# A hybrid decoder layer on eight cores: the projection units of the memory key steps are dealt to other stages, and the last norm's root moves from VectorE to ScalarE

## The chip, the cores and the metric

The kernel runs on the eight cores of one Trainium2 chip. Each core works on 64 of the 512 tokens; no core talks to another, and each reads the whole stream of weights for itself. The metric is the device time in microseconds (us) of the slowest core. Engines are named as in the profile: PE (TensorE), ACT (ScalarE), DVE (VectorE), POOL (GpSimd), SP (SyncE, which here only issues DMAs).

## The reference

One layer with three gated mixers, float32, 512 tokens of width 2048:

```python
h = RMSNorm_pre(x);  z = h @ W_in            # one projection, columns shared by all branches
A: retention, 8 heads, chunks of 128, decay, GroupNorm per head, SiLU gate
B: indexer scores -> top 128 keys per token -> softmax with ALiBi, 8 heads, SiLU gate
C: cross-attention into 256 memory tokens (RMSNorm(mem) @ W_kv), 4 heads, SiLU gate
merged = sum_b sigmoid(g_b) * (y_b @ W_up_b);  out = merged @ W_o
x = x + out * rsqrt(mean(out * out) + 1e-6) * post_norm_w
```

## The kernel before

**Work.** Keys and values are not computed for all tokens. A query is multiplied into the key weights, and the product with all tokens of x (or mem); the weighted sums of x are multiplied with the value weights. So each weight tile is used once per core, against the core's own 64 tokens. The tiles come in one stream of 396 units of 128 x 1024 floats (512 KB), in the order in which they are used. A *projection unit* (`group_unit`, line 934: two matmul instructions, four records in the trace) multiplies one tile with the core's own rows; `absorb_keys` (952) and `value_products` (1075) use the tiles of the key and value weights, and the kinds `xT` and `mT` bring x and mem themselves.

**Stream and ring.** SP issues the stream in pairs of units (line 606, 1 MB a pair) into a ring of 6 pairs, 12 units. A pair may be issued only when both units that held its place have been used (`used`, for `xT` and `mT` `lo_ready`): wait lines 596 to 600.

**Stages.** First the groups rq and iq of the projections; then 16 key steps of retention and 16 of the sparse branch (s = 0 to 31); the value steps of both (`U` 0 to 31, in pairs); 16 key steps of the memory branch (s = 32 to 47); its value steps; the up projections of memory, and last the 32 units of `out`. In a key step s PE runs the key unit into one PSUM bank, ACT copies it out (`kz`, line 757), PE turns it in step s + 1 (`T`, line 968), ACT and DVE write its two parts (`tr`, lines 767 and 1375), and PE multiplies it with all keys (`S`, lines 996 to 1003), for two steps at once after every second step. The next key unit waits until ACT has copied the bank out.

**The planner.** `make_schedule(backlog)` writes one list of items, which all engines follow. Its `catch_up(least, reserve)` puts projection units of the next group into the list: at least `least` of them, and more while the planner's clock of PE is more than `backlog` ahead of its clock of the stream's landing. `catch_up(1, reserve)` stands in every key step, 0 to 47. `even_schedule` raises `backlog` in steps of 0.25 until more than 4 units are left for the end, and takes the last value before: 3.25 in this kernel. The small matmuls (mean squares `sums`, line 1099; index keys `ik`, 1134; turns, 1084) share one bank and stand in the list too, some at a fixed number of units after their cause (`after`).

**The last norm.** After the 32 `out` units ACT sums the squares (`row_squares`, 831), PE adds them (`total`, 1236), and DVE computes the inverse root in `row_factors` (1581 to 1587): a seed by an integer shift and three Newton steps. Then DVE writes the output rows (1661), and SP stores them (622).

Of the kernel before, what the change touches and what calls it, by code (L numbers as in the profile page):

```python
# [25 lines left out]
P = 128  # L26
# [71 lines left out]
def make_schedule(backlog):  # L98
# [206 lines left out]
    for s in range(32, 48):  # L305
        key_step(s, 32)
        if s == 35:
            emit("sums", 0)
            after(2, "spread", 0)
        elif s in (43, 45):  # L310
            row_tile(32 + (s - 43) // 2)
        catch_up(1, reserve)
    last_key_steps(47)
    after(1, "softmax", M)
    after(2, "exps", M)
# [86 lines left out]
def build(nc, stream, own_rows, consts, norms, ikw, post_w, out):  # L402
    with ExitStack() as ctx:
# [64 lines left out]
        x_sum, _ = place("x_sum", [P, 2, SEQ])  # L468
        gn_4, _ = place("gn_4", [P, 4, 4])
        mark, _ = place("mark", [P, 2])  # L470
        twice, ident = cst[:, 0:P], cst[:, P + 4:]
        pos, pos_t, logg, nslope = [cst[:, P + n:P + n + 1] for n in range(4)]

# [52 lines left out]
            sem("misc_full"), sem("misc_free"), sem("pt_hi_done"), sem("pt_lo_done"), sem("relu_used"), sem("chosen"))  # L526
        gate_done, silu_done, up_done = sem("gate_done"), sem("silu_done"), sem("up_done")
        u_full, u_ready, y_ready = sem("u_full"), sem("u_ready"), sem("y_ready")
        weighed, row_sq, row_sum, final = sem("weighed"), sem("row_sq"), sem("row_sum"), sem("final")
        own_dve, own_pool = sem("own_dve"), sem("own_pool")  # L530

        def raw_place(u):
# [152 lines left out]
        def _(act):  # L685
# [142 lines left out]
            def row_squares(g):  # L828
# [2 lines left out]
                nc.scalar.activation(sq_out[:, :], ps[:, (ROWS_P + g) % 2, :], ACT.Square,  # L831
                                     accum_out=ssq[:, g:g + 1]).then_inc(row_sq, 1)

            def own_squares():
                act.wait_ge(small_in, 48)
                nc.scalar.activation(junk[:, :, :], x_again[:, :, :], ACT.Square,
                                     accum_out=r_own[:, 1:2]).then_inc(own_sq, 1)
# [7 lines left out]
            for it in SCHEDULE:  # L845
# [6 lines left out]
                if kind == "unit":  # L852
                    split(it[1])
                    if UNITS[it[1]] == ("out", 0, 15):
                        gains_spread()
                elif kind == "take":
                    if JOBS[it[1]][0] in TURNED:
                        take(it[1])
# [3 lines left out]
                elif kind == "spread":  # L862
                    if it[1]:
                        spread_factors_out(it)
                elif kind == "gate":
                    gate(it[1], it[2])
                elif kind == "keys out":
                    keys_out_of(it[1])
                elif kind == "tsplit":
                    keys_hi(it[1])  # L870
                elif kind == "xsplit":
                    rows_hi(it[1])
                elif kind == "usplit":
                    values_out(it[1])
                elif kind == "decay":
                    decays()
                elif kind == "exps":
                    exps(it[1])
                elif kind == "PT":
                    turned_weights_hi(it)  # L880
                elif kind == "idx":
                    index_relu(it[1])
                elif kind == "rows":
                    row_squares(it[1])

        @block.tensor
        def _(pe):
# [352 lines left out]
        def _(dve):  # L1240
# [336 lines left out]
            def row_factors():  # L1577

                a, y, u, z = [ssq[:, n:n + 1] for n in range(4, 8)]
                total = ps[:, MISC, 0:1]  # L1580
                st.also(V.tensor_scalar(z, total, -0.5 / D, -0.5 * EPS, ALU.mult, ALU.add))
                st.then(V.tensor_scalar(a, total, 1.0 / D, EPS, ALU.mult, ALU.add))
                st.then(V.tensor_scalar(u.bitcast(I32), a.bitcast(I32), 1, None, ALU.logical_shift_right))
                st.then(V.tensor_scalar(y.bitcast(I32), u.bitcast(I32), -1.0, RSQRT_SEED, ALU.mult, ALU.add))
                for _ in range(3):
                    st.then(V.tensor_scalar(u, y, y, z, ALU.mult, ALU.mult))
                    st.then(V.tensor_scalar(y, u, 1.5, y, ALU.add, ALU.mult))

            own_rows_weighed()

# [155 lines left out]
```

## Time and profile before

| what | us |
|---|---|
| three runs: lowest, median, highest | 649.1, 650.28, 669.15 |
| the profiled execution, its own time | 648.42 |
| its span, slowest core (core 7) | 646.6 |
| spans of the eight cores | 642.6 to 646.6 |
| PE busy on core 7 | 581.5 |
| DVE, ACT, POOL busy on core 7 | 171.8, 149.0, 67.7 |

The profiled execution's own time is 1.8 us above its span, which runs from the first to the last instruction. Where no core is named, a row is of core 7. A busy time of an engine says little by itself here: PE and the DMA engines are both busy for most of the span, and which of them others wait for changes from stage to stage.

### The profile page before, as it was taken

What the parts mean: (1) busy time and instruction counts of PE and PEld (TensorE: products, weight loads), DVE (VectorE), ACT (ScalarE), POOL (GpSimd) and SP (SyncE); (2) the same over time, 40 slices, a digit from 0 to 9 for tenths busy, and PEclk for the clock granted to TensorE, in tenths of its full rate; (3) what the DMA queues carried; (4) which work ended last, traced back from release to release, by engine and by line L of the source; (5) the groups of instructions that cost most, each with busy time, mean ns of one, the idle gap of its engine ahead of it and who ended that gap; (6) DMA issues with size and microseconds to landing.
All of it is one profiled execution on the core that took longest, in us unless ns stands there. A gap on an engine that the chain in (4) does not pass through costs nothing.

```text
span 646.6 us, 9781 instructions; the slowest of 8 cores (642.6 to 646.6 us)
## 1 busy us (share of the span) xinstructions
PE 581.5 (90%) x4064; PEld 345.2 (53%) x4064; DVE 171.8 (27%) x328; ACT 149.0 (23%) x254; POOL 67.7 (10%) x60
## 2 busy tenths in 40 slices
PE   4676998999999999999999999999899999966674
PEld 2123755655546667665567577677566467611111
DVE  2213422143449821233111003013222322021002
ACT  1115523113222222113212112044132232100010
POOL 1016420000000000001222000003200022000000
PEclk9877989999999999999999999999999999999999
DMA  8999997999999999999899999999999999999993
GB/s 262 339 342 340 340 311 235 331 332 339 340 334 341 331 338 326 342 318 340 278 333 343 316 336 341 341 339 342 334 333 340 343 338 335 337 336 343 343 338 129
DMA packets 29566, 210.13 MB, mean 325 GB/s; under 512 B 3409, under 2 KB 3537, under 8 KB 4305
## 3 DMA queue, kind: packets, MB, share of 16 engines
q1 hardware_dynamic: 29522, 209.50, 95.9%
q8 instruction: 33, 0.54, 0.3%
q14 instruction: 11, 0.09, 0.1%
HBM read 208.96 MB, written 0.52 MB: 324 GB/s over the span
## 4 chain that ended last, share of the span: by engine, by line
PE 67%; DMA 24%; DVE 5%; ACT 2%; POOL 1%; issue 1%; SPq 0%; DVEq 0%; ACTq 0%
PE ps L934 28%; DMA raw<-stream 24%; PE ps L1075 7%; PE ps L952 4%; PE ps L1054 4%; PE ps L1055 4%; PE ps L1056 4%; PE ps L996 3%; PE ps L998 3%; PE ps L997 3%; PE ps L968 3%; PE ps L1027 2%; PE ps L1134 1%; DVE top L1531 1%; DVE score L1533 1%
## 5 line engine op out<-in xcount | busy, mean ns | idle before, releaser
L934 PE MATMUL ps<-raw,own 128*64 128x512 f32 x832 | 206.1, 623 | 17.1 <-DMA raw<-stream 17.1
L934 PEld LDWEIGHTS ps<-raw,own 128*64 128x64 f32 x832 | 54.8, 141 | 106.3 <-issue 77.5
L642 POOL TENSOR_TENSOR x_sum<-both_x 128x512 f32<-128x512 f32 (+1 forms) x32 | 32.3, 1013 | 320.7 <-PE ps L1027 320.7
L952 PEld LDWEIGHTS ps<-raw,q 128*64 128x64 f32 x768 | 46.3, 142 | 35.1 <-issue 23.4
L1375 DVE SCALAR_TENSOR_TENSOR tr<-ps,nw,tr 128x512 fp32r<-128x512 f32 (+1 forms) x48 | 31.7, 661 | 101.4 <-ACT tr L767 101.2
L952 PE MATMUL ps<-raw,q 128*64 128x128 f32 x768 | 52.8, 282 | 6.2 <-DMA raw<-stream 5.2
L757 ACT ACTIVATE kz<-ps 128x512 f32<-128x512 f32 (+1 forms) x48 | 25.2, 526 | 129.4 <-PE ps L952 129.4
L793 ACT ACTIVATE ut<-ps,nw 128x512 f32<-128x512 f32 (+1 forms) x48 | 29.5, 616 | 102.2 <-PE ps L1056 102.2
L1054 PE MATMUL ps<-pt_hi,both_x 128*128 128x256 f32 (+3 forms) x160 | 51.9, 324 | 0.4 <-DVE mark L1466 0.4
L1075 PE MATMUL ps<-raw,ut 128*64 128x128 f32 x768 | 51.2, 277 | 0.0
L1055 PE MATMUL ps<-pt_lo,both_x 128*128 128x256 f32 (+3 forms) x160 | 50.3, 314 | 0.0
L1056 PE MATMUL ps<-pt_hi,both_x 128*128 128x256 f32 (+3 forms) x160 | 50.3, 314 | 0.0
L1075 PEld LDWEIGHTS ps<-raw,ut 128*64 128x64 f32 x768 | 42.2, 137 | 11.9 <-issue 11.1
L996 PE MATMUL ps<-both_x,tr 128*128 128x512 f32 (+1 forms) x128 | 44.3, 346 | 0.0
L1382 DVE TENSOR_TENSOR both_x<-ps,both_x 128x512 fp32r<-128x512 f32 (+1 forms) x32 | 17.9, 558 | 96.9 <-ACT both_x L775 96.8
L934 PE MATMUL ps<-raw,m_own 128*64 128x512 f32 x128 | 30.9, 605 | 13.5 <-DMA raw<-stream 13.5
L998 PE MATMUL ps<-both_x,tr 128*128 128x512 f32 (+1 forms) x128 | 41.5, 324 | 0.0
L997 PE MATMUL ps<-both_x,tr 128*128 128x512 f32 (+1 forms) x128 | 41.4, 324 | 0.0
L1054 PEld LDWEIGHTS ps<-pt_hi,both_x 128*128 128x128 f32 x160 | 30.1, 188 | 17.4 <-issue 14.8
L1263 DVE TENSOR_TENSOR both_x<-raw,both_x 128x1024 fp32r<-128x1024 f32 x12 | 19.1, 1589 | 57.8 <-ACT both_x L712 57.8
L767 ACT ACTIVATE tr<-ps,nw 128x512 fp32r<-128x512 f32 (+1 forms) x48 | 29.6, 617 | 13.3 <-PE ps L968 13.3
L1056 PEld LDWEIGHTS ps<-pt_hi,both_x 128*128 128x128 f32 x160 | 30.3, 189 | 1.4
(191 smaller groups left out, 543.1 us busy)
## 6 DMA issues: line engine op xcount, KB each, us to landing
raw<-stream SPq DMA_DIRECT2D x197, 1024.0 KB, 11.6
raw<-stream SPq DMA_DIRECT2D x2, 512.0 KB, 13.7
ik_raw<-ikw SPq DMA_DIRECT2D x1, 640.0 KB, 22.5
x_again<-own_rows SPq DMA_DIRECT2D x1, 512.0 KB, 3.8
out<-o_rows SPq DMA_DIRECT2D x2, 256.0 KB, 2.0
cst<-consts SPq DMA_DIRECT2D x1, 130.0 KB, 3.7
nw<-norms SPq DMA_DIRECT2D x1, 20.0 KB, 3.6
post_row<-post_w SPq DMA_DIRECT2D x1, 8.0 KB
```

Of the source, the lines that this page charges most:

```text
L642: nc.gpsimd.tensor_tensor(x_sum[:, n % 2, 0:tokens_in(s)], hi.bitcast(F32), lo.bitcast(F32), ALU.add).then_inc(x_summed, 1)
L767: nc.scalar.activation(t_parts(s)[0], ps[:, TURNED_KEYS, 0:columns(s // 16)], ACT.Copy, scale=nw[:, col:col + 1]).then_inc(t_hi, 1)
L934: ins = mm(ps[T * par:T * par + T, p % 2, :], rows[:, k, :], w[:, GC * par:GC * par + GC], start=k == 0, stop=k == units_of(name) - 1)
L952: ins = mm(ps[rows, KEYS, at:at + P], q_of[m][:, n, :], w[:, P * n:P * n + P], start=n == 0 or n == (2 if m == M else 1), stop=n == 7 or m ...
L996: mm(dst, q_hi, k_hi, start=first and bool(opens), stop=False, skip_group_check=True)
L997: mm(dst, q_hi, k_lo, start=False, stop=False, skip_group_check=True)
L998: ins = mm(dst, q_lo, k_hi, start=False, stop=last, skip_group_check=True)
L1054: mm(dst[:, col:], x_hi, pt_hi[m][:, lo:hi], start=k == 0, stop=False, skip_group_check=True)
L1055: mm(dst[:, col:], x_hi, pt_lo[m][:, lo:hi], start=False, stop=False, skip_group_check=True)
L1056: ins = mm(dst[:, col:], x_lo, pt_hi[m][:, lo:hi], start=False, stop=last, skip_group_check=True)
L1075: ins = mm(ps[rows, bank, at:at + P], u_of[:, T * h:T * h + T], w[:, P * n:P * n + P], start=first and n < 2, stop=last, skip_group_check= ...
L1375: V.scalar_tensor_tensor(out=lo, in0=ps[:, TURNED_KEYS, 0:columns(s // 16)], scalar=nw[:, col:col + 1], in1=hi.bitcast(F32), op0=ALU.mult, ...
```

## The change

In the memory key steps `catch_up` is called with 0 in place of 1, so that a step gets a projection unit only when the planner's PE clock is ahead by more than `backlog`. As the same number of units has to go somewhere, `even_schedule` now stops at another value, 2.5, and with it the number of units in every other stage changes. The first norm of the kernel, the group norm and the key factors keep their roots on DVE; only the last norm takes it on ACT (`root_of`), once early on a value that is not used, and once on the mean square. DVE then takes the reciprocal and makes one Newton step.

```diff
--- before.py
+++ after.py
@@ -309,7 +309,7 @@
             after(2, "spread", 0)
         elif s in (43, 45):
             row_tile(32 + (s - 43) // 2)
-        catch_up(1, reserve)
+        catch_up(0, reserve)
     last_key_steps(47)
     after(1, "softmax", M)
     after(2, "exps", M)
@@ -468,6 +468,7 @@
         x_sum, _ = place("x_sum", [P, 2, SEQ])
         gn_4, _ = place("gn_4", [P, 4, 4])
         mark, _ = place("mark", [P, 2])
+        root, _ = place("root", [P, 1])
         twice, ident = cst[:, 0:P], cst[:, P + 4:]
         pos, pos_t, logg, nslope = [cst[:, P + n:P + n + 1] for n in range(4)]
 
@@ -526,7 +527,8 @@
             sem("misc_full"), sem("misc_free"), sem("pt_hi_done"), sem("pt_lo_done"), sem("relu_used"), sem("chosen"))
         gate_done, silu_done, up_done = sem("gate_done"), sem("silu_done"), sem("up_done")
         u_full, u_ready, y_ready = sem("u_full"), sem("u_ready"), sem("y_ready")
-        weighed, row_sq, row_sum, final = sem("weighed"), sem("row_sq"), sem("row_sum"), sem("final")
+        weighed, row_sq, final = sem("weighed"), sem("row_sq"), sem("final")
+        mean_ready, root_ready = sem("mean_ready"), sem("root_ready")
         own_dve, own_pool = sem("own_dve"), sem("own_pool")
 
         def raw_place(u):
@@ -830,6 +832,9 @@
                 at_least(act, row_sq, g)
                 nc.scalar.activation(sq_out[:, :], ps[:, (ROWS_P + g) % 2, :], ACT.Square,
                                      accum_out=ssq[:, g:g + 1]).then_inc(row_sq, 1)
+
+            def root_of(a):
+                nc.scalar.activation(root[:, 0:1], a, ACT.Sqrt).then_inc(root_ready, 1)
 
             def own_squares():
                 act.wait_ge(small_in, 48)
@@ -853,6 +858,7 @@
                     split(it[1])
                     if UNITS[it[1]] == ("out", 0, 15):
                         gains_spread()
+                        root_of(r_own[:, 0:1])
                 elif kind == "take":
                     if JOBS[it[1]][0] in TURNED:
                         take(it[1])
@@ -882,6 +888,10 @@
                     index_relu(it[1])
                 elif kind == "rows":
                     row_squares(it[1])
+                elif kind == "total":
+                    act.wait_ge(mean_ready, 1)
+                    act.wait_ge(root_ready, 1)
+                    root_of(ssq[:, 4:5])
 
         @block.tensor
         def _(pe):
@@ -1578,13 +1588,12 @@
 
                 a, y, u, z = [ssq[:, n:n + 1] for n in range(4, 8)]
                 total = ps[:, MISC, 0:1]
+                V.tensor_scalar(a, total, 1.0 / D, EPS, ALU.mult, ALU.add).then_inc(mean_ready, 1)
                 st.also(V.tensor_scalar(z, total, -0.5 / D, -0.5 * EPS, ALU.mult, ALU.add))
-                st.then(V.tensor_scalar(a, total, 1.0 / D, EPS, ALU.mult, ALU.add))
-                st.then(V.tensor_scalar(u.bitcast(I32), a.bitcast(I32), 1, None, ALU.logical_shift_right))
-                st.then(V.tensor_scalar(y.bitcast(I32), u.bitcast(I32), -1.0, RSQRT_SEED, ALU.mult, ALU.add))
-                for _ in range(3):
-                    st.then(V.tensor_scalar(u, y, y, z, ALU.mult, ALU.mult))
-                    st.then(V.tensor_scalar(y, u, 1.5, y, ALU.add, ALU.mult))
+                dve.wait_ge(root_ready, 2)
+                st.then(V.reciprocal(y, root[:, 0:1]))
+                st.then(V.tensor_scalar(u, y, y, z, ALU.mult, ALU.mult))
+                st.then(V.tensor_scalar(y, u, 1.5, y, ALU.add, ALU.mult))
 
             own_rows_weighed()
 
```

The next rows show the instructions in the order in which an engine takes them; the last number of a row counts equal neighbours, and two matmul instructions of line 934 (944 after the change) are one projection unit.

**PE at retention key steps 4 and 5.** `ps<-raw,own` is a projection unit, `ps<-raw,q_67` the key unit, `ps<-cst,kz` the turn `T`. Before:

```order
L1120 MATMUL ps<-ik_raw,own 64x16 x16
L934 MATMUL ps<-raw,own 64x512 x4
L952 MATMUL ps<-raw,q_67 64x128 x8
L968 MATMUL ps<-cst,kz 128x2x4x16 x4
L934 MATMUL ps<-raw,own 64x512 x2
L952 MATMUL ps<-raw,q_67 64x128 x8
L968 MATMUL ps<-cst,kz 128x2x4x16 x4
L996 MATMUL ps<-both_x,tr 128x512
```

Now, at the same steps:

```order
L1130 MATMUL ps<-ik_raw,own 64x16 x16
L944 MATMUL ps<-raw,own 64x512 x8
L962 MATMUL ps<-raw,q_67 64x128 x8
L978 MATMUL ps<-cst,kz 128x2x4x16 x4
L944 MATMUL ps<-raw,own 64x512 x2
L962 MATMUL ps<-raw,q_67 64x128 x8
L978 MATMUL ps<-cst,kz 128x2x4x16 x4
L1006 MATMUL ps<-both_x,tr 128x512
```

Four projection units stand ahead of key step 4 where there were two. Counted along the whole list, the stream units that stand ahead of a point change like this:

| point in the list | before | now |
|---|---|---|
| unit `xT` 7, the last of x | 39 | 41 |
| mean squares of x, `sums` (line 1099) | 42 | 46 |
| first index-key matmuls (line 1134) | 53 | 57 |
| last key step ahead of the value steps, `T` 31 | 162 | 168 |
| value step `U` 2 | 177 | 183 |
| value step `U` 30 | 269 | 275 |
| memory value step `U` 32 | 317 | 318 |

The turn of the group iq (line 1084) and ACT's and DVE's work on it stood directly ahead of `T` 7 before; now four projection units and key step 8 stand between them.

**PE at memory key steps 6 and 7.** Before:

```order
L934 MATMUL ps<-raw,own 64x512 x2
L952 MATMUL ps<-raw,q_67 64x128 x8
L968 MATMUL ps<-cst,kz 128x128 x2
L934 MATMUL ps<-raw,own 64x512 x2
L952 MATMUL ps<-raw,q_67 64x128 x8
L968 MATMUL ps<-cst,kz 128x128 x2
L996 MATMUL ps<-both_x,tr 128x256
L997 MATMUL ps<-both_x,tr 128x256
```

Now, at the same steps (`y_ret` is a projection unit of the up weights):

```order
L944 MATMUL ps<-raw,y_ret 64x512 x2
L962 MATMUL ps<-raw,q_67 64x128 x8
L978 MATMUL ps<-cst,kz 128x128 x2
L962 MATMUL ps<-raw,q_67 64x128 x8
L978 MATMUL ps<-cst,kz 128x128 x2
L1006 MATMUL ps<-both_x,tr 128x256
L1007 MATMUL ps<-both_x,tr 128x256
```

The unit between the two key steps is gone: the second key unit follows the turn of the first directly. Of 16 such units in the memory key steps 11 are left.

**ACT in the last norm.** Before:

```order
L775 ACTIVATE both_x<-ps 128x256 x2
L793 ACTIVATE ut<-ps,nw 128x256 x2
L775 ACTIVATE both_x<-ps 128x256
L793 ACTIVATE ut<-ps,nw 128x256 x2
L842 ACTIVATE post_b<-ps 128x512 x2
L831 ACTIVATE sq_out,ssq<-ps 128x512 x2
```

Now:

```order
L795 ACTIVATE ut<-ps,nw 128x256 x2
L847 ACTIVATE post_b<-ps 128x512 x2
L837 ACT_TABLE_LOAD
L837 ACTIVATE root<-r_own 128x1
L833 ACTIVATE sq_out,ssq<-ps 128x512 x2
L837 ACTIVATE root<-ssq 128x1
```

A table load and a root that nobody reads stand ahead of the two sums of squares, and the root that counts stands behind them.

**DVE in the last norm.** Before:

```order
L1574 TENSOR_TENSOR o_w<-ps,post_b 128x512 x2
L1581 TENSOR_SCALAR ssq<-ps 128x1
L1582 TENSOR_SCALAR ssq<-ps 128x1
L1583 TENSOR_SCALAR ssq<-ssq 128x1
L1584 TENSOR_SCALAR ssq<-ssq 128x1
L1586 TENSOR_SCALAR ssq<-ssq 128x1
L1587 TENSOR_SCALAR ssq<-ssq 128x1
L1586 TENSOR_SCALAR ssq<-ssq 128x1
L1587 TENSOR_SCALAR ssq<-ssq 128x1
L1586 TENSOR_SCALAR ssq<-ssq 128x1
L1587 TENSOR_SCALAR ssq<-ssq 128x1
L1661 SCALAR_TENSOR_TENSOR o_rows<-o_w,ssq,x_again 128x512 x2
```

Now:

```order
L1584 TENSOR_TENSOR o_w<-ps,post_b 128x512 x2
L1591 TENSOR_SCALAR ssq<-ps 128x1
L1592 TENSOR_SCALAR ssq<-ps 128x1
L1594 RECIPROCAL ssq<-root 128x1
L1595 TENSOR_SCALAR ssq<-ssq 128x1
L1596 TENSOR_SCALAR ssq<-ssq 128x1
L1670 SCALAR_TENSOR_TENSOR o_rows<-o_w,ssq,x_again 128x512 x2
```

Eight instructions of the inverse root (1583 to 1587) have become three (1594 to 1596), behind a wait for ACT.

## Rows read from the trace of the kernel before

**Rows 1.** Span and granted clock of two of the eight cores.

```profile
core 2: 645.4 us, clock 0.986
core 7: 646.6 us, clock 0.982
```

**Rows 2.** The page: DMA share in 40 slices; the stream's queue (packets, MB, share).

```profile
DMA  8999997999999999999899999999999999999993
...
q1 hardware_dynamic: 29522, 209.50, 95.9%
```

**Rows 3.** A piece of the chain that ended last (start, length).

```profile
451.16 12.78 DMA raw<-stream
```

**Rows 4.** Busy time in stretches, core 7.

```profile
core 7: us, PE busy (x) PEld busy (x) DVE busy (x) ACT busy (x) POOL busy (x), PEclk, DMA share, GB/s
90.00:96.00 6.00, 6.00 (x35) 3.59 (x35) 0.50 (x1) 0.60 (x1) 1.21 (x4) 1.00 0.82 257
102.00:114.00 12.00, 11.28 (x71) 7.33 (x68) 2.75 (x4) 2.52 (x4) 0.00 (x0) 1.00 0.64 212
302.00:314.00 12.00, 12.00 (x82) 7.27 (x80) 1.53 (x3) 2.25 (x5) 2.35 (x3) 1.00 0.78 286
114.00:300.00 186.00, 184.57 (x1204) 110.27 (x1202) 79.95 (x143) 45.50 (x78) 5.45 (x4) 1.00 0.99 334
```

**Rows 5.** The same columns for two stretches of core 2.

```profile
102.00:114.00 12.00, 12.00 (x61) 6.67 (x61) 1.45 (x2) 0.44 (x1) 0.00 (x0) 1.00 0.81 275
302.00:314.00 12.00, 12.00 (x86) 6.93 (x86) 1.38 (x2) 2.46 (x4) 2.56 (x2) 1.00 0.94 293
```

**Rows 6.** The source line of the stream's transfers (606), core 7.

```profile
DMA to landing us min/median/max: 6.0/11.6/21.4
```

**Rows 7.** What PE waited for from 60 to 108 us (total, times, longest).

```profile
PE ps L1099 <- POOL sqs L672: 1.5, 1, 1.5
PE ps L952 <- ACT kz L757: 1.1, 1, 1.1
...
PE ps L968 <- DVE tr L1375: 0.7, 1, 0.7
```

**Rows 8.** PE in one pair of memory key steps (start, length).

```profile
475.52 1.04 PE L952 MATMUL ps<-raw,q 128*64 128x128 f32 x16
476.50 0.44 PE L968 MATMUL ps<-cst,kz 128*128 128x128 f32 x2
476.87 1.08 PE L934 MATMUL ps<-raw,own 128*64 128x512 f32 x4
477.77 1.04 PE L952 MATMUL ps<-raw,q 128*64 128x128 f32 x16
...
480.54 0.65 PE L934 MATMUL ps<-raw,own 128*64 128x512 f32 x2
```

**Rows 9.** ACT beside it.

```profile
476.61 0.38 ACT L757 ACTIVATE kz<-ps 128x256 f32<-128x256 f32 x1 [2.84 <-PE ps L952]
```

**Rows 10.** DVE in the last norm, from its first instruction to the output rows.

```profile
640.45 0.15 DVE L1581 TENSOR_SCALAR ssq<-ps 128x1 f32<-128x1 f32 x1
640.52 0.15 DVE L1582 TENSOR_SCALAR ssq<-ps 128x1 f32<-128x1 f32 x1
...
641.08 0.27 DVE L1586 TENSOR_SCALAR ssq<-ssq 128x1 f32<-128x1 f32 x1
...
642.75 1.42 DVE L1661 SCALAR_TENSOR_TENSOR o_rows<-o_w,ssq,x_again 128x512 f32<-128x512 f32 x2
```

**Rows 11.** A small exponential on ACT, a reciprocal on DVE, the table load.

```profile
287.23 1.66 DVE L1435 TENSOR_REDUCE nmax<-pw 128x1 f32<-128x128 f32 x4
...
288.93 0.40 ACT L808 ACTIVATE pw<-pw,nmax 128x128 f32<-128x128 f32 x1 [10.46 <-DVE nmax L1435]
...
293.49 0.17 DVE L1451 RECIPROCAL rinv<-rsum 128x4 f32<-128x4 f32 x1
...
0.72 1.28 ACT L836 ACT_TABLE_LOAD   x1 [0.72 <-PEq L1736]
```

## The prediction

> **What bounds the kernel now.** I read the slices of the page first. The DMA engines are near full from the start to the last slice, and the stream's queue takes 95.9% of the span [rows 2]. The order of reading after that is: who ends last, where the DMA engines have holes, and what PE is doing there.
>
> The chain that ended last has PE in its middle and the stream at its end: from 451 us on its long pieces are waits for the stream [rows 3]. As every core must bring the same 396 units whatever their order, its end is the time of the transfers, plus the holes in them, plus the tail behind the last landing. An engine's share of busy time misleads here: PE is busy for 184.57 of the 186 us from 114 to 300, but the DMA share there is 0.99 too [rows 4].
>
> One unit is 0.524 MB; at the 334 GB/s of that stretch [rows 4] it takes 1.57 us of stream. On PE a projection unit takes 0.90 us (476.87 to 477.77) [rows 8]. So where PE is behind, it falls behind by its other work and catches up 0.67 us with each projection unit. When it is behind by the whole ring, SP can't issue and the DMA engines run dry. Core 7 has three such holes [rows 4]: 6 x 0.18 = 1.1 us at 90 to 96, 12 x 0.36 = 4.3 us at 102 to 114, and 12 x 0.22 = 2.6 us at 302 to 314, together 8.0. Core 2, nearly as long [rows 1], has 12 x 0.19 = 2.3 and 12 x 0.06 = 0.7, together 3.0 [rows 5]. It has fewer holes but slower transfers, so it limits what closing them can bring.
>
> **The planner's part: the first holes.** At the first index keys (the hole at 102 to 114) four more units stand ahead, so 4 x 1.57 = 6.3 us of stream are no longer left for later. PE gets there later, but by less:
> - Two of the four stand ahead of the last x unit. Its squares go over ACT and POOL to the mean squares on PE, and PE waited 1.5 us for POOL there [rows 7]. All of this moves by 2 x 1.57 = 3.1 us. PE itself would come only 4 x 0.90 = 3.6 us later to a wait that had 1.5 us to spare, so POOL still decides: +3.1.
> - Behind it stood PE waits of 1.1 us for ACT's copy of a key step and 0.7 us for DVE's split [rows 7]. Both engines were at the index queries, whose turn now has four units and a key step (4.6 us) ahead of the next turn. I take both waits as gone: -1.8. That is a choice; between 0 and 1.8 I take 1.8, because 4.6 us is well over both.
>
> So PE reaches the first index keys 1.3 us later, with 6.3 us more stream behind it; that is 5.0 us, against 1.1 + 4.3 = 5.4 us of holes. They nearly close.
>
> **The second hole.** At `U` 2 it is six more units: 9.4 us of stream. PE is later by 1.3 and two units of 0.90, 3.1 us. The gain up to here is 9.4 - 3.1 = 6.3 us, or 4.5 if the two waits stay. This counts both holes, and can't be more than the 8.0 that core 7 has. The rest, 1.7 us, stays as a smaller hole near 305 us. On core 2 the 3.0 us of holes are all that there is to gain. Bounds for the slowest core: 0 if the holes only move, and the 5.2 us worked out below.
>
> **The memory key steps.** These were bound by the stream: two steps cost PE 0.98 + 0.37 + 0.90 (key unit, turn, unit) and 2.77 + 0.90 for the second key, turn, two `S` and unit, 5.92 us [rows 8], against 4 x 1.57 = 6.28 of stream. Without the two units it is 0.98 + 0.37 + 2.77 = 4.12 us against 3.14, so PE falls behind. A key unit that follows the turn directly also meets a wait that units hid before: the copy of the bank starts 0.11 us after the key unit ended (476.50) and ends at 476.99 [rows 9], while the turn is over at 476.87. That is at least 0.12 us; at most, if the turn hid nothing, 0.49. I take 0.2, near the lower end, since both start points are shown. Sixteen steps with 11 units: 8 x 4.32 + 11 x 0.90 = 44.5 us of PE for 27 x 1.57 = 42.4 us of stream, so PE ends 2.1 us behind (4.4 by the upper bound). The DMA engines notice when PE is a ring behind, 12 x 1.57 = 18.8 us less the 6.0 us from issue to landing at least [rows 6], some 12.8 us. The 9 units ahead of `U` 32 and the 48 behind the memory steps give back 0.67 us each. Cost: nothing. Without that cover it would be those 2 to 4 us.
>
> **The last norm.** Before, from the first instruction at 640.45 to the output rows at 642.75 it is 2.30 us [rows 10]. Now: mean 0.15, handover to ACT 0.04 (DVE ended at 288.89, ACT began at 288.93) [rows 11], the root, handover back 0.04, reciprocal 0.17 [rows 11], a gap of 0.03, and one Newton pair, (642.75 - 641.08) / 3 = 0.56 [rows 10]. The trace shows no root. From above it is bounded by the 0.40 us of 128 columns on ACT, from below by the 0.15 us of one column on DVE [rows 10, 11]; I take 0.30, nearer the row of the same engine. Sum 1.29 us, gain 1.0 us (0.9 to 1.2). Nothing else stands on this path, and it lies behind the last landing, so it counts in full on every core.
>
> ACT loads a table once in the whole trace, 1.28 us at the start [rows 11]; the root needs a second load. The order puts it behind the copies of the gains, ahead of the second half of `out`, 16 units or 25 us of stream before the root that counts. It costs nothing there. The Trainium skill ("ScalarE: Activation LUTs", What ACT_TABLE_LOAD costs) puts a switch at 2.66 us with its drain and speaks against a root in a kernel of tanh and exp. The load agrees with the trace's 1.28 us; the drain is not shown here. If a load fell behind the sums of squares, the rule would turn the norm from a gain of 1.0 into a loss of 1.6 us.
>
> **Sum.** Core 7: 646.6 - 6.3 - 1.0 = 639.3 us. Core 2: 645.4 - 3.0 - 1.0 = 641.4 us. Core 2 is now the slowest, and the span falls by 646.6 - 641.4 = 5.2 us. The profiled execution took 648.42 us, 1.8 above its span, so 643.2 in its place. The median shown, 650.28, is 1.9 above that execution, and I put the same 5.2 on it: 645.1 us. That is 0.8%, far inside the 2% that a measurement of this kernel can tell from no change.
>
> **Rivals.**
> - *The holes move.* Units dealt forward change where PE is behind, and a later stage that had little room takes the loss over. For it: on core 7 PE is busy without a break between the holes [rows 4], so each added unit delays it. Against it: each added unit takes 1.57 us off the later stream. Only the norm is left: 649.2 us.
> - *Slower: PE becomes the bound in the memory key steps.* If each key step waited for the full round, the copy (0.38) [rows 9] and two splits of about its length with their handovers, some 1.3 us on top of its 4.12 / 2 us, PE would be 16 x 1.3 + 2.1 = 22.9 us behind after step 47. It decides from 12.8 us behind; the excess of 10.1 us is lost as a hole: 645.1 + 10.1 = 655.2. Against it: the splits (`tr`) of a step are needed only after the next key unit, and ACT and DVE are free there.
> - *The norm's move fails.* A table load behind the squares adds 1.28 us to the path in place of the gain of 1.0: 645.1 + 1.3 = 646.4.
> - *The transfers also get faster.* If core 2's slow transfers were contention in stretches that now overlap less, core 7's 639.3 would decide: 645.1 - 2.1 = 643.0.
>
> **How the numbers follow.** The forecast, with its own range of 643 to 647.5: 0.58. Faster transfers (and what lies below, to 640): 0.10. The norm's failure: 0.04. The holes move: 0.20. Slower memory steps: 0.08. The range 641.5 to 650.5 leaves out the slower case and the outermost of the faster one, and holds the other bound of no gain in the holes at 649.2. Faster by over 2% would need 637.3 us, under what all holes and the norm of core 7 give (650.28 - 9.0 = 641.3): 0.01. Slower by over 2% would be 663.3 us, beyond the slower rival: 0.02.
>
> **What would show it.** Right: the DMA share from 90 to 115 us near 0.95 or more on core 7, a smaller hole near 305 to 312; PE's waits for `kz` and `tr` at 99 to 104 us gone; some 1.3 us from the first instruction of the norm to the output rows, a table load near 618 us; core 2 among the slowest. Wrong: a hole between 450 and 520 us, a `kz` wait of over 0.5 us in each memory key step, or holes of the same total at other times.

## The result, and the profile after

| what | kernel before | with the change |
|---|---|---|
| median of five runs, us | 650.28 | 665.26 |
| lowest and highest, us | 647.14 and 669.15 | 664.49 and 666.89 |
| ratio of the times, with its 95% interval | | 1.0242 (1.0218 to 1.0266) |
| profiled execution, us | 648.42 | 664.79 |

The forecast was 645.1 us. The kernel became 2.4% slower, and the forecast's sign was wrong. The value of 669.15 before was, by its time, an execution with a lowered clock, and the ratio leaves it out; all five executions of the change look like it, those in the ratio too, which is the whole of this case.

The spans of the eight cores come first:

```profile
core 0: 636.5 us, clock 0.984
core 1: 637.8 us, clock 0.987
core 2: 663.0 us, clock 0.939
core 3: 662.8 us, clock 0.942
core 4: 660.7 us, clock 0.937
core 5: 661.7 us, clock 0.941
core 6: 638.7 us, clock 0.987
core 7: 637.9 us, clock 0.989
```

Two groups, with nothing between them. Four cores end at 636.5 to 638.7 us, 3.9 us or more below any core before (642.6 to 646.6). Four end at 660.7 to 663.0 us, and they are two neighbouring pairs with a lower mean clock. The metric is the slowest core. The page shows the slowest one, core 2, in 40 slices (PE's granted clock, DMA share):

```profile
PEclk9878998888888888999999999999999999999988
...
DMA  8999999979889888999999999999999999999994
```

From the seventh slice to the sixteenth, 100 to 260 us, the clock digit is 8, and in six of these ten slices the DMA digit is 7 or 8, where before nine of the ten had a 9 [rows 2]. The clock records give 0.812 of the full 2.4 GHz from 100.4 us for 159.6 us on core 2, and the same on cores 3, 4 and 5 from 100.2, 99.5 and 99.8 us. Cores 0, 1, 6 and 7 have 1.00 throughout this stretch. Busy times of core 7, with the columns of [rows 4]:

```profile
90.00:96.00 6.00, 5.31 (x32) 3.48 (x31) 0.67 (x1) 0.60 (x1) 0.19 (x1) 1.00 1.01 335
102.00:114.00 12.00, 12.00 (x76) 7.67 (x74) 2.19 (x3) 2.70 (x4) 0.00 (x0) 1.00 0.97 324
114.00:260.00 146.00, 144.81 (x971) 87.27 (x968) 66.31 (x118) 36.42 (x59) 3.84 (x3) 1.00 1.00 337
...
302.00:314.00 12.00, 12.00 (x80) 7.14 (x76) 2.56 (x6) 3.53 (x6) 2.56 (x2) 1.00 0.85 277
450.00:510.00 60.00, 56.92 (x546) 39.78 (x546) 17.74 (x41) 18.80 (x42) 8.06 (x7) 1.00 1.00 338
```

And of core 2:

```profile
102.00:114.00 12.00, 12.00 (x68) 8.24 (x66) 2.19 (x3) 2.84 (x4) 0.00 (x0) 0.81 0.98 318
114.00:260.00 146.00, 145.59 (x814) 84.89 (x812) 61.31 (x110) 30.30 (x49) 1.78 (x2) 0.81 0.89 289
260.00:302.00 42.00, 42.00 (x294) 25.57 (x290) 8.44 (x13) 8.88 (x14) 2.04 (x2) 1.00 0.97 315
```

On core 7 the first two holes went from 1.1 and 4.3 us to nothing and 0.4, and the third from 2.6 to 12 x 0.15 = 1.8. On core 2 PE is just as busy from 114 to 260 us (145.59 of 146) but gets 814 matmul records done where core 7 has 971, and the DMA engines idle for 0.11 x 146 = 16 us because SP finds no free place. In bytes the gap is (337 - 289) GB/s x 146 us = 7.0 MB, 21 us of stream at 337 GB/s, of the 25.1 us between the two spans. This is the row to remember: equal PE busy time, one sixth less work.

What one projection unit costs there, in a piece of core 2's chain (four records are a unit):

```profile
110.72 7.51 PE ps L944 x28
```

That is 7.51 / 7 = 1.07 us a unit, against 7.02 / 8 = 0.88 in the same place of core 7's chain before:

```profile
109.61 7.02 PE ps L934 x32
```

PE's waits from 60 to 108 us on core 7, to set beside [rows 7]:

```profile
PE ps L962 <- DMA raw<-stream: 2.1, 1, 2.1
PE ps L944 <- DMA raw<-stream: 0.8, 1, 0.8
PE ps L1094 <- ACT rkx L800: 0.7, 1, 0.7
```

The waits for POOL's squares, for `kz` and for `tr` are gone. PE's waits in the memory key steps (450 to 520 us):

```profile
PE ps L962 <- ACT kz L759: 2.0, 8, 0.6
PE ps L1120 <- DVE r_keys L1403: 0.9, 1, 0.9
```

One of them in order of time, to set beside [rows 8, 9]:

```profile
470.06 0.44 PE L978 MATMUL ps<-cst,kz 128*128 128x128 f32 x2
470.18 0.38 ACT L759 ACTIVATE kz<-ps 128x256 f32<-128x256 f32 x1 [2.45 <-PE ps L962]
...
470.70 1.09 PE L962 MATMUL ps<-raw,q 128*64 128x128 f32 x16 [0.20 <-ACT kz L759]
```

And the last norm of core 7, to set beside [rows 10], with its table load:

```profile
611.85 1.28 ACT L837 ACT_TABLE_LOAD   x1
...
613.15 0.20 ACT L837 ACTIVATE root<-r_own 128x1 f32<-128x1 f32 x1
...
632.82 0.15 DVE L1591 TENSOR_SCALAR ssq<-ps 128x1 f32<-128x1 f32 x1
632.89 0.15 DVE L1592 TENSOR_SCALAR ssq<-ps 128x1 f32<-128x1 f32 x1
633.00 0.20 ACT L837 ACTIVATE root<-ssq 128x1 f32<-128x1 f32 x1 [0.82 <-DVE ssq L1591]
633.24 0.16 DVE L1594 RECIPROCAL ssq<-root 128x1 f32<-128x1 f32 x1 [0.21 <-ACT root L837]
...
634.00 1.42 DVE L1670 SCALAR_TENSOR_TENSOR o_rows<-o_w,ssq,x_again 128x512 f32<-128x512 f32 x2
```

So every place that the prediction named did about what it said, on every core whose clock stayed. What was left to explain is the stretch at 0.81. What did PE do before it? Two stretches of core 2, where the clock then fell, and the same two of core 7, where it did not:

```profile
80.00:90.00 10.00, 10.00 (x82) 7.17 (x81) 4.02 (x18) 3.65 (x6) 3.72 (x2) 1.00 1.00 334
90.00:100.00 10.00, 9.31 (x54) 5.01 (x54) 1.99 (x3) 2.41 (x4) 3.54 (x5) 1.00 1.01 336
```

```profile
80.00:90.00 10.00, 9.94 (x81) 6.83 (x80) 3.72 (x18) 3.43 (x6) 3.72 (x2) 1.00 0.99 337
90.00:100.00 10.00, 9.31 (x54) 5.03 (x54) 2.08 (x3) 2.41 (x4) 3.55 (x5) 1.00 1.01 338
```

PE is as busy on both within 0.06 us, so its busy time on one core does not tell which pair falls. But one thing that differs from the kernel before does so on all cores: from 90 to 114 us PE stands still for 1.8 us on each core before, and for 0.7 us now. On core 7 before, these were pauses of 1.1 and 0.7 us:

```profile
101.67 1.09 PE L952 MATMUL ps<-raw,q 128*64 128x128 f32 x16 [1.08 <-ACT kz L757]
103.48 0.63 PE L968 MATMUL ps<-cst,kz 128*128 128x128 f32 x4 [0.72 <-DVE tr L1375]
```

These are the two waits whose removal the prediction booked as a gain of 1.8 us.

### The profile page after: what moved, and what is told of

Its sections match the earlier page's. It is cut to its first block, busy times and chain, and to the rows that moved or that the text cites. A ratio compares the mean times of both kernels' runs of the same rounds, so it can differ in the third digit from the quotient of the medians.

```text
span 663.0 us, 9781 instructions; the slowest of 8 cores (636.5 to 663.0 us)
## 1 busy us (share of the span) xinstructions
PE 603.6 (91%) x4064; PEld 356.7 (54%) x4064; DVE 174.3 (26%) x323; ACT 151.3 (23%) x257; POOL 67.7 (10%) x60
## 4 chain that ended last, share of the span: by engine, by line
PE 74%; DMA 20%; DVE 3%; ACT 2%; issue 1%; SPq 0%; DVEq 0%; ACTq 0%
PE ps L944 31%; DMA raw<-stream 20%; PE ps L962 7%; PE ps L1085 6%; PE ps L1064 4%; PE ps L1006 3%; PE ps L1065 3%; PE ps L1066 3%; PE ps L1007 3%; PE ps L1008 3%; PE ps L978 3%; PE ps L1037 2%; PE ps L1144 1%; PE ps L1154 1%; PE ps L1027 1%
## 5 line engine op out<-in xcount | busy, mean ns | idle before, releaser
L944 PE MATMUL ps<-raw,own 128*64 128x512 f32 x832 | 216.3, 653 | 15.2 <-DMA raw<-stream 15.1
L944 PEld LDWEIGHTS ps<-raw,own 128*64 128x64 f32 x832 | 57.5, 146 | 114.8 <-issue 87.9
L962 PE MATMUL ps<-raw,q 128*64 128x128 f32 x768 | 54.9, 289 | 6.9 <-DMA raw<-stream 4.9
L1006 PE MATMUL ps<-both_x,tr 128*128 128x512 f32 (+1 forms) x128 | 46.2, 361 | 0.0
L944 PE MATMUL ps<-raw,m_own 128*64 128x512 f32 x128 | 32.5, 630 | 14.1 <-DMA raw<-stream 14.0
L1008 PE MATMUL ps<-both_x,tr 128*128 128x512 f32 (+1 forms) x128 | 43.1, 337 | 0.0
L1007 PE MATMUL ps<-both_x,tr 128*128 128x512 f32 (+1 forms) x128 | 43.1, 337 | 0.0
L1064 PEld LDWEIGHTS ps<-pt_hi,both_x 128*128 128x128 f32 x160 | 30.1, 188 | 17.6 <-issue 14.8
L1273 DVE TENSOR_TENSOR both_x<-raw,both_x 128x1024 fp32r<-128x1024 f32 x12 | 22.9, 1911 | 57.7 <-ACT both_x L714 57.7
L1065 PEld LDWEIGHTS ps<-pt_lo,both_x 128*128 128x128 f32 x160 | 30.2, 189 | 1.4
```

The lines of the kernel that those rows point to most:

```text
L944: ins = mm(ps[T * par:T * par + T, p % 2, :], rows[:, k, :], w[:, GC * par:GC * par + GC], start=k == 0, stop=k == units_of(name) - 1)
L962: ins = mm(ps[rows, KEYS, at:at + P], q_of[m][:, n, :], w[:, P * n:P * n + P], start=n == 0 or n == (2 if m == M else 1), stop=n == 7 or m ...
L1006: mm(dst, q_hi, k_hi, start=first and bool(opens), stop=False, skip_group_check=True)
L1007: mm(dst, q_hi, k_lo, start=False, stop=False, skip_group_check=True)
L1008: ins = mm(dst, q_lo, k_hi, start=False, stop=last, skip_group_check=True)
L1064: mm(dst[:, col:], x_hi, pt_hi[m][:, lo:hi], start=k == 0, stop=False, skip_group_check=True)
```

## The experiments

There were six jobs, called A to F here. The record numbers their chips 14 (A), 0 (B and C), 4 (D), 8 (E) and 15 (F); whether B and C had the same chip is not known, and the undisturbed time of the kernel before is 648 us in B and 655 in C. All kernels of a job ran in turn with the kernel before, so ratios are taken within a job. "Long stretches" are those of the result: pairs of cores at 0.81 for 160 us and 660 to 669 us in time. A pair "with a lowered clock" is one whose mean clock over the execution is 0.95 or less, where undisturbed cores have 0.97 to 0.99; how long the stretch was is then not known.

### Job A: the parts, one by one

Plan alone, the kernel before with

```diff
-        catch_up(1, reserve)
+        catch_up(0, reserve)
```

> Only the planner's part of the change; the last norm stays on DVE as before. Theory (the new order up to about 100 us sets off a stretch of granted clock 0.81 of some 160 us on some cores): about 666 us, cores with that stretch near 663, cores without it near 638.5 (the change's 637.5 and 1.0 for the norm). Rival (the root on ACT or its table load sets it off): no 0.81 stretch, near 645.

Root alone, the change with `catch_up(1, reserve)` put back:

> Only the last norm's root on ACT; the order of the stream is that of the kernel before. Theory: no more cores with the 0.81 stretch than the kernel before, time 1.0 us under it, the norm from its first instruction to the output rows 1.3 us. Rival (root or table load): about 665 us.

The new plan only behind its first 60 stream units (the change, with the old limit ahead of them; its list begins with the same 123 items as that of the kernel before):

```diff
+        limit = 3.25 if len(units) < EARLY_UNITS else backlog
-        while todo > reserve and (n < least or pe - landed[-1] > backlog) and n < 8:
+        while todo > reserve and (n < least or pe - landed[-1] > limit) and n < 8:
```

> The change with the early order of the kernel before: the first 60 units of the stream, to the first index keys, are planned with its backlog of 3.25 (the same 123 items), all after it as the change does (28 to 30 units for all but 1 or 2). Theory (the early order decides): no 0.81 stretch beyond that of the kernel before; first hole as before (4.3 us on a core with long waits), five more units ahead of value step 2, so 642 to 645 us. Rival (the later stages or the memory key steps set it off): about 665 us.

And the new plan only in its first 60 stream units (the kernel before with the same lines, and 2.5 in place of 3.25):

> The kernel before with the early order of the change: the first 60 units planned with a backlog of 2.5 (the same 124 items as the change), memory key steps with a projection unit each, root on DVE. Theory (the early order decides): the 0.81 stretch on some pairs of cores in most runs, about 664 to 668 us; cores without it near 643. Rival (later stages): no such stretch, near 646.

Measured: plan alone 642.30 us, ratio 0.9942 (0.9921 to 0.9962); root alone 645.57, 0.9986 (0.9967 to 1.0004); late plan with root 642.94, 0.9950 (0.9933 to 0.9967); early plan alone 645.14, 0.9982 (0.9966 to 0.9997); kernel before 646.59. No part is slower, and no kernel has a long stretch in its profile, so the 664 to 668 us that two of the expectations forecast did not come. Beside these medians stand single executions with a lowered clock: 667.98 and 717.05 us among 19 of the kernel before, and 708.77 among 10 of the early plan. In root alone (core 1) the norm begins and ends so:

```profile
638.79 0.15 DVE L1591 TENSOR_SCALAR ssq<-ps 128x1 f32<-128x1 f32 x1
...
639.97 1.42 DVE L1670 SCALAR_TENSOR_TENSOR o_rows<-o_w,ssq,x_again 128x512 f32<-128x512 f32 x2
```

That is 1.18 us, as in the change. The early plan closes the first holes (the DMA share from 90 to 114 us is full on its eight cores), but brings only 1.5 us alone: its hole from 296 to 320 us is 2.8 us in the mean of the cores, against 1.9 in the kernel before. The late plan with the root brings 3.7 us, of which the root alone is 1.0. The halves are not exact: `even_schedule` stops at 2.25 in the late plan and at 3.75 in the early plan, which still has two units more than the kernel before ahead of `U` 2 (179 against 177). As the change was not run here and no part was slow, this job can't tell what makes the long stretch, nor rule out the root. Against the root speaks its place: the table load begins at 611.85 us in the result's core 7, and the stretches there began at 100 us.

### Job B: the change again

The change unedited, to see whether it is slow elsewhere too.

> The change as it is, once more, beside the kernel before. Theory (order of the stream and root together, on whatever chip, set off the 0.81 stretch): about 665 us again in every run. Rival (the stretch is a matter of the chip or its condition in the first measurement, and neither part sets it off by itself): the sum of the two parts measured alone, 646.6 - 4.3 - 1.0 = 641.3 us, with no core near 662.

Measured: 664.9 us median of eight, and all eight had one to three pairs of cores with a long stretch (13 of 32 pairs); the other cores ended at 635 to 640 us. The kernel before had a lowered clock on one or two pairs in 5 of 11 executions (661.0 to 684.5 us), and 647.7 to 649.1 us in the others. Only the profiled execution shows when a stretch begins; the others are known by the span and mean clock of each core. Two cores of the profile, and the long window of core 1:

```profile
core 1: 663.4 us, clock 0.940
...
core 7: 640.3 us, clock 0.988
```

```profile
114.00:260.00 146.00, 145.59 (x812) 84.78 (x810) 62.02 (x111) 30.31 (x49) 2.53 (x2) 0.81 0.95 290
```

The picture of the result comes back, with other pairs. It is no property of certain cores, and the kernel before has it too, less often.

### Job C: change, halves, and one pause put back

The kernel `late_turn` is the change with one item of the list moved: the turn of the group iq (`TURN_AFTER` 3 units after its last) comes 5 units later, directly ahead of `T` 7, where it stood in the kernel before. It gives PE its 1.8 us of waits back, and nothing else in the list moves.

```diff
-        turned = start + TURN_AFTER - 1 + (NORM_AFTER if job[0] == "or" else 0)
+        turned = start + TURN_AFTER - 1 + (NORM_AFTER if job[0] == "or" else LATE if job[0] == "iq" else 0)
```

> The change as it is, as the control of this chip. Theory (the order up to 100 us makes the 0.81 stretch likelier, the chip decides whether it comes at all): where the kernel before shows it in part of its runs, the change shows it on at least one pair of cores in nearly all runs, 664 to 666 us; where the kernel before never shows it, about 5 us under the kernel before.

> The change with the early order of the kernel before (first 60 units). Theory: as many pairs of cores with the 0.81 stretch as the kernel before on this chip, clean runs about 3.5 us under it. Rival (something later in the change sets it off): as many as the change.

> The kernel before with the early order of the change. Theory: as many pairs of cores with the 0.81 stretch as the change on this chip. Rival: as many as the kernel before.

> The change with one item moved: the turn of the index queries stands five units later, directly ahead of turn 7 of the key steps, as in the kernel before; all else is the same. PE's waits for ACT and DVE of about 1.8 us ahead of 104 us come back. Theory a (this pause kept the clock up in the kernel before): pairs with the 0.81 stretch fall to the kernel before's share, clean runs 0 to 1 us above the change's clean runs. Theory b (it is the denser work from 75 to 95 us): as many pairs as the change.

Measured, with the kernel before at 655.04: change 649.85, 0.9909 (0.9878 to 0.9939); late plan 651.84, 0.9951 (0.9926 to 0.9976); early plan 656.06, 1.0003 (0.9987 to 1.0020); late turn 652.86, 0.9954 (0.9931 to 0.9977). No long stretch came, so the question stood. But every kernel, that before too, was 8 to 11 us over its time in jobs A and E. The profiled executions here have many short stretches at 0.812, of 4 to 7.5 us on one die of the change (at 115, 154, 171, 206, 518 and 564 us on cores 4 and 5) and two of 15 us on the other (205 and 564 us). For the change, which took 9.1 us more than in job E, they do not explain it: its DMA share stays at 1.00 through them, and what is lower is the rate at that share, also ahead of 100 us, where the only lower clock is that of short stretches at 1.2 GHz. Core 0 of the change here, and then in job E:

```profile
20.00:100.00 80.00, 62.15 (x404) 33.64 (x406) 23.60 (x38) 28.71 (x37) 25.87 (x15) 0.91 1.00 335
320.00:600.00 280.00, 264.09 (x2104) 170.42 (x2102) 53.92 (x106) 62.80 (x118) 29.81 (x27) 0.99 1.00 334
```

```profile
20.00:100.00 80.00, 60.74 (x420) 32.93 (x421) 24.43 (x38) 28.84 (x37) 25.91 (x15) 0.96 1.00 342
320.00:600.00 280.00, 264.07 (x2107) 168.79 (x2106) 53.96 (x106) 61.76 (x117) 29.81 (x27) 1.00 1.00 337
```

In the mean of the eight cores it is 332.5 against 337.6 GB/s from 320 to 600 us, 1.5% less, which over the whole stream is some 9 us. Why the transfers were slower in this job is not known. The change still gained its 0.9% there.

### Job D: the same, and shorter runs of units

The fourth kernel tests a rival: that runs of many projection units without a break bring the clock down. It is the change with at most 4 in a row from one call:

```diff
-        while todo > reserve and (n < least or pe - landed[-1] > backlog) and n < 8:
+        while todo > reserve and (n < least or pe - landed[-1] > backlog) and n < CAP:
```

> The change with the early order of the kernel before (first 60 units), once more. Theory (the early order makes the long 0.81 stretch likely): on a chip where the kernel before shows a stretch of some 160 us in part of its runs, as many pairs of cores with it as the kernel before, clean runs 3.5 to 5 us under it. Rival (something later in the change): at least one pair in nearly every run, about 665 us.

> The kernel before with the early order of the change, once more. Theory: on such a chip at least one pair in nearly every run, 665 to 669 us. Rival: as the kernel before.

> The change with the turn of the index queries five units later, as in the kernel before. Theory a (the pause of 1.8 us ahead of 104 us kept the stretch away): as many pairs as the kernel before, clean runs near 642 to 645 where the kernel before takes 648. Theory b (denser work before it): as many as the change.

> The change with at most 4 projection units between two steps in place of 8 (the backlog that the planner then finds differs; 56 units stand ahead of the first index keys, 164 ahead of step 31). Theory (stretches begin in long runs of projection units): fewer pairs with a 0.81 stretch than the change, on a chip with short stretches fewer of them too. Where no stretch comes, within 2 us of the change. Rival (runs of units don't matter): as many as the change.

Measured, with the kernel before at 648.32: late plan 643.45, 0.9924 (0.9900 to 0.9948); early plan 647.43, 0.9990 (0.9972 to 1.0008); late turn 643.22, 0.9922 (0.9902 to 0.9943); shorter runs 645.88, 0.9967 (0.9947 to 0.9986), and in 2 of its 10 executions a pair or two had a lowered clock (669.39 and 692.07 us). So had 3 of 19 executions of the kernel before (701.72, 706.3 and 718.82 us). Long runs of units are not needed for a lowered clock; whether they make it likelier is not shown, since the change was not run here. Shortening them leaves less than half of late turn's gain.

### Job E: the change where it is undisturbed

> The change as it is, the control of this chip for the three that follow. Where the kernel before shows the 160 us stretch of clock 0.81 in part of its runs: about 665 us in every run. Where no such stretch comes: 4 to 6 us under the kernel before.

> The change with the early order of the kernel before. Theory (early order decides on the stretch): pairs of cores with the stretch as in the kernel before; clean runs 1 to 2 us above clean runs of the change, as the first hole stays. Rival (later parts): as the change.

> The change with the turn of the index queries five units later. Theory a (the pause decides on the stretch): as the kernel before in pairs with a stretch. Theory b: as the change. Clean runs: 1 us above the change by the two waits of 1.8 us that come back, if the ledger of the prediction holds, with the DMA share from 102 to 114 us lower.

> The kernel before with the early order of the change. Theory: pairs with a stretch as the change. Rival: as the kernel before. Clean runs: 0 to 1.5 us under the kernel before.

Measured, with the kernel before at 647.37: change 640.71, 0.9913 (0.9893 to 0.9933), and none of its four executions disturbed; late plan 643.15, 0.9935 (0.9910 to 0.9960); late turn 642.21, 0.9932 (0.9914 to 0.9950); early plan 645.95, 0.9983 (0.9963 to 1.0002). One of 19 executions of the kernel before had two pairs with a lowered clock (670.86 us). Two of the five executions of the late plan took 718 us, with all four cores of one die at a mean clock of 0.81 to 0.83: a third form of the same thing, over a whole die and all or nearly all of the span. The windows from 102 to 114 and 302 to 314 us, first of the change (core 1):

```profile
102.00:114.00 12.00, 12.00 (x76) 7.75 (x74) 2.19 (x3) 2.85 (x4) 0.00 (x0) 1.00 0.99 320
...
302.00:314.00 12.00, 12.00 (x78) 7.21 (x76) 2.67 (x6) 3.53 (x6) 2.56 (x2) 1.00 0.80 270
```

then one of late turn (core 6), with two of its waits:

```profile
102.00:114.00 12.00, 10.20 (x66) 6.97 (x64) 3.56 (x5) 4.56 (x7) 0.00 (x0) 1.00 0.95 324
```

```profile
PE ps L963 <- ACT kz L760: 1.1, 1, 1.1
PE ps L979 <- DVE tr L1386: 0.7, 1, 0.7
```

PE pauses for 12 - 10.20 = 1.8 us again, and the kernel is 642.21 - 640.71 = 1.5 us slower than the change. The intervals of the two ratios overlap a little, so the 1.5 us has a wide margin.

### Job F: late turn where the kernel before is disturbed

> The change with the turn of the index queries five units later, a last time in case the chip shows the 160 us stretch of clock 0.81. Theory a (PE's pause of 1.8 us ahead of 104 us kept it away): stretches on no more pairs of cores than the kernel before, part of the runs clean. Theory b (the pause doesn't matter): about 665 us in nearly every run. On a chip without it: 4 to 5.5 us under the kernel before.

Measured: late turn 641.68 us median of six (641.07 to 642.46), with no long stretch in any. The kernel before, in turn with it, had one or two pairs with a long stretch in 10 of 11 executions (665.4 to 669.3 us) and took 647.39 in the other. The kernel before has one undisturbed execution, too few for a ratio; against that one it is 641.68 to 647.39. Cores 0 and 2 of late turn:

```profile
core 0: 639.3 us, clock 0.989
...
core 2: 636.0 us, clock 0.990
```

So neither the change's plan nor its root brings the long stretch by itself: this kernel has both and differs from the change in one item of the list, which gives back a pause of 1.8 us, and it escaped where the kernel before, which has that pause too, did not. The change itself was not run in this job, so that the pause kept the stretch away is not shown.

## Why the prediction was wrong, point by point

- **The step that failed** is one that the prediction never wrote down: that PE's clock stays as the profile of before has it. All its unit prices (0.90 us a unit, 0.98 a key unit) and the words "an added unit takes 0.67 us less than its stream" are at 1.00. At 0.81 a unit takes 1.07 us, the rest of PE's work grows alike, and from 100 to 260 us PE, not the stream, is the bound: 25 us on the disturbed cores. Its highest time, 655.2 us, priced waits and never the clock. The median before had one run of 669.15 beside it, 19 us above; that was the sign in the given times, and it was not priced. The sum had nothing for it; the runs show 0.812 for 160 us on two pairs of cores in the profile, and by their mean clocks two to four such pairs in each of the five executions.
- **The first holes:** right. DMA share 1.01 and 0.97 on core 7 (forecast "near 0.95 or more"), the waits for `kz` and `tr` gone. The price of 1.8 us for them agrees with late turn in job E, 1.5 us; in job C the difference was 652.86 - 649.85 = 3.0, but there both had short stretches, and late turn's profile more of the long kind (three of 15 us on cores 0 to 3, where the change's has two).
- **The second hole:** right, 1.8 us of a forecast 1.7.
- **Which part gains:** the prediction gave 5.0 of 6.3 us to the first holes. Measured alone, the early plan brought 0.0 to 0.2% (at most 1.5 us); a part of what it saved was lost again in a larger hole near 305 us (2.8 against 1.9 us in job A). The ledger counts both holes together, and only with the late plan do both shrink. On top of the late plan the early one is worth 2.4 us (643.15 - 640.71, job E).
- **The memory key steps:** right that they cost nothing. A wait for `kz` in eight of them, 0.25 us each (forecast 0.2), the DMA share 1.00 from 450 to 510 us.
- **The last norm:** 632.82 to 634.00, 1.18 us; forecast 1.29, since the root took 0.20 and not 0.30 us. The gain is 2.30 - 1.18 = 1.1. The table load at 611.85 was hidden, as behind the first sum of squares (613.26) ACT had nothing to do until 631.49. Of the drain that the Trainium skill ("ScalarE: Activation LUTs", What ACT_TABLE_LOAD costs) counts with a switch the trace shows nothing: the load begins 0.01 us after ACT's last work ended (611.24 + 0.60), and the root 0.02 us after the load's end.
- **Core 2 as the limit:** not borne out. It had the lowered clock in the first measurement; in job E it ended at 637.1 us in the change's profile, and core 1 was last with 638.9. That its slow transfers before belonged to that one execution is likely from this, not shown. The gain in job E was 647.37 - 640.71 = 6.7 us, where the prediction took 5.2 because of core 2 and 6.3 + 1.0 = 7.3 for core 7.
- **The sum:** core 7 at 637.9 us (forecast 639.3), 8.7 us less. The three holes give 1.1 + 3.9 + 0.8 = 5.8 of it and the norm 1.1. Most of the rest is a term that the prediction left out: it read the DMA share of 0.99 between the holes as full, but 0.01 of 186 us is 1.9 us, and from 114 to 302 us the share is now 1.00. Without a long stretch the change is at 0.9913 in job E and 0.9909 in job C; the forecast was 645.1 / 650.28 = 0.9920. That these are so near is in part luck, as the forecast took the smaller gain of core 2, which did not decide.

**What stays open** is what sets off the long stretch. Shown: in the two profiles that hold it, it comes on pairs of neighbouring cores, at 99.5 to 100.4 us, for 160 us. Executions with a lowered clock on a pair or a die, by spans and mean clocks (the kernel before's first row by its time alone):

| measurement | kernel before | change | late turn |
|---|---|---|---|
| the first | 1 of 5 | 5 of 5 | |
| job A | 2 of 19 | | |
| job B | 5 of 11 | 8 of 8 | |
| job C | 0 of 23 | 0 of 4 | 0 of 10 |
| job D | 3 of 19 | | 0 of 4 |
| job E | 1 of 19 | 0 of 4 | 0 of 10 |
| job F | 10 of 11 | | 0 of 6 |

So in the two measurements in which the change was slow it met the state more often than the kernel before, 13 of 13 against 6 of 16; in jobs C and E it never did.

Not needed for a lowered clock: the root and the new plan (the kernel before has neither), long runs of units (job D). Not enough for it: the change's plan and root together (late turn in job F). Untested: either half of the plan, the root alone and late turn beside a change that is slow. Left, and only argued, is that the place of PE's pauses near 100 us against those of the other cores decides, in a job where the state is near. For it speaks late turn's 0 of 6 in job F; against it that the kernel before has the same pause.

The Trainium skill ("TensorE: Matmul & The Clock Gate", Seeing it yourself) tells of a peak-current limit that takes a whole die to 13/16 of the clock. The level agrees with the measured 0.812, and the whole die with the form of 718 us; in the result single pairs fell, with the next pair of the same die at 1.00. By its reading the load of several cores counts and not that of one, which agrees with the equal busy times of PE on cores 2 and 7.

## What to carry to other kernels

When a run among those given is some per cent above the rest, look at the clock of each core first and price that state as a rival: here PE was busy for 99% of 160 us, so 0.81 of the clock had nowhere to hide, and the same ledger that was right to 1.5 us for core 7 was off by 22 for core 2 (641.4 forecast, 663.0 measured). Judge an edit on a core of unchanged clock, and then ask how often the disturbed state comes with it, on more than one chip. When a whole job is slow at an unchanged DMA share, look at the rate before blaming the clock. Of the kernels here late turn is the one to take: it was faster than the kernel before in all four of its jobs, 0.992 to 0.995 where no long stretch came, none of its 30 executions had one, and it took 642 us where the kernel before took 667. Where no stretch comes, the change is 1.5 us faster; that it would have been slow in job F is not shown.

## What was unexpected of the hardware

- Beside 1.2 and 2.4 GHz the records have a third level, 0.812 of the latter, in three forms: pairs of cores for 160 us (25 us lost of 640), stretches of 4 to 15 us (job C, in the change with the DMA share still at 1.00), and by its mean clock a whole die for all or nearly all of the span (718 us). Executions of 685 to 709 us, with pairs at mean clocks of 0.84 to 0.94, lie between the forms.
- The two cores of a pair fall and rise within 0.3 us of each other, each counted from its own first instruction, while the next pair, with the same instructions, stays at 1.00.
- The same kernel's stream ran at 332.5 GB/s in one job and at 337.6 in another, both at a DMA share of 1.00 (320 to 600 us, mean of the cores).
- A root of 128 x 1 on ACT takes 0.20 us, and the handovers before and behind it 0.03 and 0.04 us.
